# A decoder layer on eight cores: the recurrent branch's projection in plain float32 pairs of 64 columns, a ring of 13, and biases multiplied into PSUM

## What was changed

Projection and gates use plain float32, each 128 x 128 block of weights as two matmuls of 64 columns into the two halves of the partitions, straight from the ring tile, the gate buffer and `x_in`, which holds all of x; the split pieces and the window copy of x are gone. `xr` tiles are freed when TensorE has used them. The ring has 13 places throughout. Seven bias vectors' rows, before broadcast by DMA and added on VectorE, are now one table of 28 x 512; a 28 x 128 selection matrix times its rows opens each accumulation in PSUM. The sigmoids' tanh then reads PSUM directly, and the gate weights have two buffers.

```diff
-ROWS = ("b_cg", "b_ca", "b_grnn", "b_gconf", "b_out")
+WINDOWS = ("cg0", "ca0", "cg1", "ca1")
+SQUARES = ("grnn", "gconf", "cfo")
+BIAS_ROWS = 2 * len(WINDOWS) + 4 * len(SQUARES) + 8
+PICKS = [(n, "own") for n in WINDOWS] + [(n, b) for n in SQUARES for b in range(2)] + [("halo", k) for k in range(2)]
 
 LN_ROWS = ("g1", "be1", "g2", "be2", "g3", "be3")
 NLN = len(LN_ROWS)
 
 
-RING, MORE = 7, 6
-SLOTS_ALL = RING + MORE
+SLOTS_ALL = 13
...
-    order = [("xw", 0), ("xr", 0), ("xw", 1), ("xw", 2), ("xw", 3)]
+    order = [("xr", 0)]
...
-        ring = [sb(f"ring{i}", [P, D]) for i in range(RING)]
+        ring = [sb(f"ring{i}", [P, D]) for i in range(SLOTS_ALL)]
...
-        w_hi = [sb(f"w_hi{i}", [P, HALF], F32R, actx) for i in range(2)]
-        w_lo = [sb(f"w_lo{i}", [P, HALF], F32R, actx) for i in range(2)]
-        x_hi = sb("x_hi", [P, KC * SEQ], F32R, actx)
-        x_lo = sb("x_lo", [P, KC * SEQ], F32R, actx)
+        bias_rows = sb("bias_rows", [BIAS_ROWS, BANK], ctx=actx)
+        bias_pick = sb("bias_pick", [BIAS_ROWS, len(PICKS) * P], ctx=actx)
...
-        def load_row(eng, name, dst):
-
-            if name[:-1] in row_names:
-                src = dram["rows"][ROWS.index(name[:-1])]
-                k = int(name[-1])
-                for n, start, w in ((OWN, 0, BANK), (HALO, BANK, M)):
-                    for b in range(P // n):
-                        part = src[k * HALF + b * w:k * HALF + (b + 1) * w]
-                        eng.dma_start(dst[b * n:(b + 1) * n, start:start + w], part.unsqueeze(0).to_broadcast([n, w]))\
-                           .then_inc(row_in[name], 16)
-                return
-            src = dram["rows"][ROWS.index(name)]
-            for k in range(2):
-                eng.dma_start(dst[k * OWN:(k + 1) * OWN, :],
-                              src[k * HALF:(k + 1) * HALF].unsqueeze(0).to_broadcast([OWN, HALF]))\
-                   .then_inc(row_in[name], 16)
+            return x_in[:, (k + 1) * SEQ - OWN:(k + 1) * SEQ]
+
+        def xwin(k):
+
+            return x_in[:, (k + 1) * SEQ - WIN:(k + 1) * SEQ]
...
-                    if old is None:
-                        if place[t] >= RING:
-                            sp.wait_ge(xr_half, 2 * KC)
-                    elif old[0] == "xw":
-                        sp.wait_ge(x_lo_made, old[1] + 1)
-                        sp.wait_ge(x96_made, old[1] + 1)
-                    elif old[0] == "xr":
-                        sp.wait_ge(w_lo_made, 2 * old[1] + 2)
-                    else:
...
+                def load_x(q):
+                    sp.dma_start(x_in[:, q * D:(q + 1) * D], dram["xw"][q]).then_inc(x_in_at[q], 16)
+
+                load_x(0)
                 for t in order_a:
                     load(t)
-                    if t == ("xw", 3):
+                    if t == ("xr", 0):
+                        for q in range(1, 4):
+                            load_x(q)
                         sp.dma_start(vec[:, :], dram["vecs"]).then_inc(vec_in, 16)
+                        sp.dma_start(bias_rows[:, :], dram["bias_rows"]).then_inc(bias_in, 16)
+                        sp.dma_start(bias_pick[:, :], dram["bias_pick"]).then_inc(bias_in, 16)
                         sp.dma_start(mask[:, :], dram["mask"].to_broadcast([P, SEQ])).then_inc(mask_in, 16)
-                        sp.dma_start(gw[:, :], dram["gates_w"][0]).then_inc(gw_in, 16)
+                        sp.dma_start(gw[0][:, :], dram["gates_w"][0]).then_inc(gw_in[0], 16)
...
+                def bias(to, name, part, start=0):
+                    w = to.shape[-1]
+                    at_pick = PICKS.index((name, part)) * P
+                    pe.matmul(to, bias_pick[:, at_pick:at_pick + P], bias_rows[:, start:start + w], start=True, stop=False)
+
                 def square_tile(p, lhs, t, first, last, w=HALF):
 
                     in_ring(pe, t)
+                    if first and t[0] in SQUARES:
+                        for b in range(2):
+                            bias(psum[:, 2 * p + b, :], t[0], b)
+                        first = False
...
+                    if t[1] == 0:
+                        pe.wait_ge(bias_in, 32)
+                        bias(win_own[t[0][:2]], t[0], "own")
+                        bias(win_halo[t[0][:2]], "halo", int(t[0][2]), M * (t[0][:2] == "ca"))
...
-                def xr(c, s):
-
+                def xr(c):
+
+                    in_ring(pe, ("xr", c))
                     if c:
                         pe.wait_ge(V.sem, V.at(f"xp{c - 1}"))
-                    pe.wait_ge(w_lo_made, 2 * c + s + 1)
-                    for k in range(HK):
-                        kk = s * HK + k
+                    for k in range(KC):
                         if c == 0 and k % 4 == 0:
-                            pe.wait_ge(x_lo_made, kk // 4 + 1)
-                        wh, wl = w_hi[s][:, k * P:(k + 1) * P], w_lo[s][:, k * P:(k + 1) * P]
-                        xh, xl = x_hi[:, kk * SEQ:(kk + 1) * SEQ], x_lo[:, kk * SEQ:(kk + 1) * SEQ]
-                        pe.matmul(xr_bank, wh, xh, start=kk == 0, stop=False)
-                        pe.matmul(xr_bank, wh, xl, start=False, stop=False)
-                        ins = pe.matmul(xr_bank, wl, xh, start=False, stop=kk == KC - 1)
-                    ins.then_inc(xr_half, 1)
+                            pe.wait_ge(x_in_at[k // 4], 16)
+                        for j in range(2):
+                            ins = pe.matmul(xr_bank[j * OWN:(j + 1) * OWN, :],
+                                            tile(("xr", c))[:, k * P + j * OWN:k * P + (j + 1) * OWN],
+                                            x_in[:, k * SEQ:(k + 1) * SEQ], start=k == 0, stop=k == KC - 1)
+                    ins.then_inc(tile_used.sem, tile_used.mark(("xr", c)))
...
                 def lru_gates(c):
-                    pe.wait_ge(V.sem, V.at(f"gw_lo{c}"))
-                    pe.wait_ge(V.sem, V.at(f"xc_lo{c}"))
+                    pair_of = c // GATE_PAIR
+                    pe.wait_ge(gw_in[pair_of % 2], 16 * (pair_of // 2 + 1))
+                    pe.wait_ge(V.sem, V.at(f"conv{c}_3"))
                     if c:
                         pe.wait_ge(A.sem, A.at(f"thi{c - 1}"))
+                    start = c % GATE_PAIR * 2 * P
                     for j in range(2):
-                        wh, wl = gw_hi[:, j * P:(j + 1) * P], gw_lo[:, j * P:(j + 1) * P]
-                        pe.matmul(psum[:, 2 + j, :], wh, xc_hi[:, :], start=True, stop=False)
-                        pe.matmul(psum[:, 2 + j, :], wh, xc_lo[:, :], start=False, stop=False)
-                        ins = pe.matmul(psum[:, 2 + j, :], wl, xc_hi[:, :], start=False, stop=True)
+                        for h in range(2):
+                            w = gw[pair_of % 2][:, start + j * P + h * OWN:start + j * P + (h + 1) * OWN]
+                            ins = pe.matmul(psum[h * OWN:(h + 1) * OWN, 2 + j, :], w, xc[:, :], start=True, stop=True)
                     ins.then_inc(E.sem, E.mark(f"gates{c}"))
...
-                def w_los(c, s):
-                    dve.wait_ge(w_hi_made, 2 * c + s + 1)
-                    dve.tensor_tensor(w_lo[s][:, :], tile(("xr", c))[:, s * HALF:(s + 1) * HALF],
-                                      w_hi[s][:, :].bitcast(F32), ALU.subtract).then_inc(w_lo_made, 1)
...
-                        dve.tensor_tensor(t1[:, :], pair(2), xres[:, :], ALU.add).then_inc(V.sem, V.mark("grnn"))
...
-                    for n, to, row in (("cg", t1, xres), ("ca", t2, gfm)):
-                        dve.tensor_tensor(to[:, 0:BANK], win_own[n], row[:, 0:BANK], ALU.add)\
-                           .then_inc(V.sem, V.mark(f"{n}{k}_own"))
-                        dve.tensor_tensor(to[:, BANK:BANK + M], win_halo[n], row[:, BANK:BANK + M], ALU.add)\
-                           .then_inc(V.sem, V.mark(f"{n}{k}"))
-                    dve.wait_ge(V.sem, V.at(f"ca{k}"))
-                    dve.wait_ge(A.sem, A.at(f"th_c{k}"))
-                    dve.scalar_tensor_tensor(t2[:, 0:BANK + M], t1[:, 0:BANK + M], 1.0, t2[:, 0:BANK + M], ALU.add, ALU.mult)\
-                       .then_inc(V.sem, V.mark(f"c{k}"))
+                    for name, start, w, to in (("own", 0, BANK, win_own["ca"]), ("", BANK, M, win_halo["ca"])):
+                        dve.scalar_tensor_tensor(t2[:, start:start + w], t1[:, start:start + w], 1.0, to, ALU.add, ALU.mult)\
+                           .then_inc(V.sem, V.mark(f"c{k}{name}"))
...
-                    start = c % GATE_PAIR * 2 * P
-                    dve.wait_ge(A.sem, A.at(f"gw_hi{c}"))
-                    dve.tensor_tensor(gw_lo[:, :], gw[:, start:start + 2 * P], gw_hi[:, :].bitcast(F32), ALU.subtract)\
-                       .then_inc(V.sem, V.mark(f"gw_lo{c}"))
-                    dve.wait_ge(A.sem, A.at(f"xc_hi{c}"))
-                    dve.tensor_tensor(xc_lo[:, :], xc[:, :], xc_hi[:, :].bitcast(F32), ALU.subtract)\
-                       .then_inc(V.sem, V.mark(f"xc_lo{c}"))
...
```

(111 more changed lines are left out.)

61 lines of the change are left out of this document (11 added, 50 removed).

## What the kernel has to compute

```python
def _hybrid_mixer(x, w_in, b_in, ...):
    proj = x @ w_in + b_in                        # 2048 -> 6 x 2048
    xr, gr, ca, cg, g_rnn, g_conf = jnp.split(proj, IN_SPLITS, axis=-1)
    xr = _causal_dwconv(xr, rnn_conv_w, rnn_conv_b)            # 4 taps
    h = _rg_lru(xr, rnn_w_a, rnn_b_a, rnn_w_x, rnn_b_x, rnn_lambda)   # 16 blocks of 128, then a scan
    y_rnn = (h * jax.nn.gelu(gr)) @ w_rnn_out
    c = ca * jax.nn.sigmoid(cg)
    c = _causal_dwconv(c, conf_dw_w, conf_dw_b)                # 31 taps
    c = jax.nn.silu(_layer_norm(c, conf_ln_g, conf_ln_b))
    y_conf = c @ w_conf_out + b_conf_out
    merged = jax.nn.sigmoid(g_rnn) * y_rnn + jax.nn.sigmoid(g_conf) * y_conf
    return merged @ w_mix_out

def reference(x, mem, ...):
    mix = _hybrid_mixer(x, ...)
    x = _layer_norm(DN_ALPHA * x + mix, ln1_g, ln1_b)
    xa = _memory_cross_attention(x, mem, xa_w_q, xa_w_k, xa_w_v, xa_w_o)
    x = _layer_norm(DN_ALPHA * x + xa, ln2_g, ln2_b)
    ff = _peer(x, peer_w_q, peer_sub_keys, peer_u, peer_v)     # 128 expert rows a token, u and v
    return _layer_norm(DN_ALPHA * x + ff, ln3_g, ln3_b)
```

## Baseline

| | us |
|---|---|
| kernel, median of 3 runs (lowest to highest) | 1186.7 (1182.35 to 1187.36) |
| profiled execution, span of the slowest core | 1163.6 |
| the other cores' spans | from 1156.1 |
| PE busy in the span | 946.5 (81%) |
| DVE busy | 518.0 (45%) |
| ACT busy | 212.4 (18%) |
| DMA: bytes read and written, mean rate | 376.26 MB, 323 GB/s |
| shares of the chain that ended last | DMA 40%, PE 37%, DVE 12%, issue 7% |

### One profiled run, no edit

How to read it: one execution, slowest core, us unless ns; L and a number is a source line. 1 busy time by engine, 2 the same in 40 slices (tenths; PEclk the granted TensorE clock), 3 DMA queues, 4 the chain that set the end, 5 groups by cost and what they waited for, 6 DMA issues and landing times.

```text
span 1163.6 us, 11506 instructions; the slowest of 8 cores (1156.1 to 1163.6 us)
## 1 busy us (share of the span) xinstructions
PE 946.5 (81%) x4712; PEld 448.6 (39%) x4712; DVE 518.0 (45%) x899; ACT 212.4 (18%) x285; POOL 129.3 (11%) x148
## 2 busy tenths in 40 slices
PE   4799999999889999898679996825999768666665
PEld 3455455555445556333126531712434322111111
DVE  4334478778774743401001000489999870000001
ACT  4334133433234553300001100110000000000000
POOL 1000000000000000000000010042334322322310
PEclk9999999999999999898999999766555658999999
DMA  9998799999999989999999999899999999999996
GB/s 261 314 320 276 240 327 330 335 331 333 339 323 348 311 291 311 321 349 345 335 347 340 335 342 339 271 324 345 344 320 347 344 326 343 345 331 340 346 327 239
DMA packets 54852, 376.26 MB, mean 323 GB/s; under 512 B 6392, under 2 KB 7032, under 8 KB 10000
## 3 DMA queue, kind: packets, MB, share of 16 engines
q1 hardware_dynamic: 33328, 235.80, 60.4%
q0 software_dynamic: 18432, 134.23, 33.9%
q10 hardware_dynamic: 3040, 5.51, 1.8%
HBM read 373.94 MB, written 0.52 MB: 322 GB/s over the span
## 4 chain that ended last, share of the span: by engine, by line
DMA 40%; PE 37%; DVE 12%; issue 7%; ACT 3%; ACTq 1%; SPq 0%; POOL 0%; DVEq 0%; POOLq 0%
DMA ring<-d_peer_v,expert_rows 16%; PE psum L417 8%; DMA ring<-d_peer_u,expert_rows 6%; PE psum L460 4%; PE psum L461 4%; PE psum L462 4%; PE psum L430 4%; DMA ring<-d_cg 3%; DMA ring<-d_k 3%; DMA ring<-d_xo 3%; DMA ring<-d_q 3%; DMA ring<-d_mix 2%; PE psum L646 2%; DVE work L1407 2%; DMA ring<-d_rnn 2%
## 5 line engine op out<-in xcount | busy, mean ns | idle before, releaser
L767 PE MATMUL psum<-ring,act_spread 128*64 128x512 f32 x512 | 124.7, 612 | 64.5 <-DMA ring<-d_peer_v,expert_rows 64.5
L750 PE MATMUL psum<-x_rows,pick_row 128*128 128x512 f32 x256 | 140.9, 681 | 22.6 <-DVE work L1407 22.2
L1407 DVE SCALAR_TENSOR_TENSOR work<-ring,psum 128x1024 f32<-128x1024 f32 x128 | 148.0, 1218 | 13.1 <-DMA ring<-d_peer_u,expert_rows 11.5
L460 PE MATMUL psum<-x_hi,w_hi 128*128 128x512 f32 x256 | 103.1, 403 | 16.0 <-DVE w_lo L1008 14.1
L417 PE MATMUL psum<-ring,work 128*64 128x512 f32 x384 | 92.8, 622 | 25.4 <-DMA ring<-d_xo 10.7
L1246 DVE SCALAR_TENSOR_TENSOR residual<-residual,psum 128x1024 f32<-128x1024 f32 x3 | 3.7, 1221 | 244.8 <-PE psum L767 194.3
L461 PE MATMUL psum<-x_lo,w_hi 128*128 128x512 f32 x256 | 101.1, 395 | 0.0
L462 PE MATMUL psum<-x_hi,w_lo 128*128 128x512 f32 x256 | 101.0, 395 | 0.0
L750 PEld LDWEIGHTS psum<-x_rows,pick_row 128*128 128x128 f32 x256 | 62.4, 301 | 100.0 <-DVE work L1407 98.4
L417 PE MATMUL psum<-ring,x_window 128*64 128x512 f32 x384 | 87.5, 598 | 10.1 <-DMA ring<-d_gconf 6.3
L767 PEld LDWEIGHTS psum<-ring,act_spread 128*64 128x64 f32 x512 | 32.2, 138 | 157.5 <-DMA ring<-d_peer_v,expert_rows 109.0
(11 more groups left out here) (226 smaller groups left out, 1047.3 us busy)
## 6 DMA issues: line engine op xcount, KB each, us to landing
ring<-d_xr SPq DMA_DIRECT2D x16, 1024.0 KB, 14.6
ring<-d_cg SPq DMA_DIRECT2D x16, 1024.0 KB, 17.9
ring<-d_ca SPq DMA_DIRECT2D x16, 1024.0 KB, 13.9
ring<-d_gr SPq DMA_DIRECT2D x16, 1024.0 KB, 10.8
ring<-d_grnn SPq DMA_DIRECT2D x16, 1024.0 KB, 12.0
ring<-d_gconf SPq DMA_DIRECT2D x16, 1024.0 KB, 17.4
ring<-d_rnn SPq DMA_DIRECT2D x16, 1024.0 KB, 16.1
ring<-d_cfo SPq DMA_DIRECT2D x16, 1024.0 KB, 10.3
```

What stands on the lines that cost most here:

```text
L460: pe.matmul(xr_bank, wh, xh, start=kk == 0, stop=False)
L750: ins = pe.matmul(psum[:, 2 + 2 * (i % 3) + b, :], pick[:, t * QUAD:(t + PARTS) * QUAD], x_rows[:, k * HALF + b * BANK:k * HALF + (b + 1) ...
L767: ins = pe.matmul(psum[k * OWN:(k + 1) * OWN, b, :], spread[:, n * OWN:(n + 1) * OWN], ring[g % SLOTS_ALL][:, k * HALF + b * BANK:k * HALF ...
L1407: dve.scalar_tensor_tensor(junk[k][:, :], ring[t % SLOTS_ALL][:, k * HALF:(k + 1) * HALF], 1.0, pair(1 + i % 3), ALU.mult, ALU.mult, accum ...
```

## Measured

Change in run time: +1.9%.

| | before | after |
|---|---|---|
| runs, median of 4 (lowest to highest), us | 1187.0 (1182.4 to 1240.3) | 1218.8 (1205.8 to 1295.1) |
| ratio, 95% interval | | 1.0189 (1.0142 to 1.0236) |
| profiled execution: slowest core, fastest core, us | 1163.6, 1156.1 | 1204.0, 1185.4 |
| median of the eight cores' spans, us | 1159.2 | 1194.8 |
| DMA over the span | 376.3 MB, 323 GB/s | 373.4 MB, 310 GB/s |

The kernel became slower by 1.9%, 22 us; forecast were 1192 us with a range up to 1206.

A forecast was written before the change was run, and what follows sets the result against it. TensorE was taken to bound the kernel until the merge (+35 us, near 520), then DMA: 67 tiles x 3.10 = 208 us, last output tile about 728, 5 us later, nothing changed behind it; 1192 us, range 1177 to 1206.

The forecast's parts named there:

- TensorE's sum: Mixer until the branches merge: projections +48 us, gates +4, bias rows +11, less waits and opening; +35 us, merged near 520.
- 28 us of waits that would go: Mixer: waits for split weights and split convolution, 14.1 + 7.0 us, and some 7 us of opening would be gone.
- the 14.1 us put down to the split weights: TensorE's waits for the split weights before the merge, 14.1 us, counted as gone.
- The wait for the split convolution: TensorE's wait for the split convolution before the merge, 7.0 us, counted as gone.
- The ring of 13 lets the loads run ahead through the mixer, so at 520 it should hold 13 of the 16 mixing tiles.: Prefetch at the merge: 3 + 64 tiles left, 208 us, last output tile at about 728, 5 us later than before.
- TensorE's own work in between fits inside: From merge to last output-projection tile: TensorE's work, 76 us from the scores on, fits within the 208 us of loads.
- The counter-case: Mixer: VectorE and ScalarE, freed of splits, cut idle time, pairs overlap better; merge at about 505, stream 10 us earlier, 1177 us.

## Afterwards

### Why the prediction was wrong

The kernel was forecast at 1192 us, half a per cent slower, and came out 1.9% slower, ratio 1.0189 (1.0142 to 1.0236).

**Main cause.** TensorE bounds the mixer, and the projection of the recurrent branch costs it more in the new form: 16 pairs of 64-column plain float32 matmuls take 13.73 us, where 48 single-pass float32r matmuls took 11.10 us. Over 16 stages that is 42 us, of 53 us more TensorE work until the branches are merged (442 to 495 us busy, mean of the eight cores). The merge moved by 41 us (480.5 to 521.7), and the end followed by 36 (spans 1159.4 to 1195.0), because the loads for what comes next were held back until the last projection had ended and could win back only 7 us. (The timed runs say 22 us; the trace before was a short execution.) Each half was tested in the changed kernel. With a quarter of every projection left out, 55 us of TensorE's work, the four cores whose clock was full in the mixer ended 48 us sooner, and the time was 0.99 of the kernel before (0.9744 to 1.0049). With the load order alone altered they ended 26 us sooner (20 to 41 by core).

**TensorE's sum: near the mark by luck.** Forecast was a merge 35 us later: +48 us for the projections, +4 for the gates, +11 for the bias rows, together 63 us of work, less 28 us of waits that would go. It came 41 us later on average and 51 on core 0, but neither part was right. The work was 53 us: a pair cost 0.858 us, not the 0.90 of the square tiles, which had their start in the figure. TensorE's idle time until the merge fell by 12 us (38.3 to 26.5), not 28. Half of the 28 was misread: the 14.1 us put down to the split weights are one wait, that of the first matmul for the first tile, which also has to be split. It stayed, as it is mostly the load. Core 7 before and then after:

```profile
14.12 0.79 PE L460 MATMUL psum<-x_hi,w_hi 128*128 128x512 f32 x1 [14.12 <-DVE w_lo L1008]
```

```profile
12.37 15.39 PE L444 MATMUL psum<-x_in,ring 128*64 128x512 f32 x64 [12.37 <-DMA ring<-d_xr]
```

The wait for the split convolution, 7.0 us, did go. Waits for `grnn` and `gconf` tiles grew, from 6.6 to 11.8 us on core 0.

**The step that failed: "The ring of 13 lets the loads run ahead through the mixer, so at 520 it should hold 13 of the 16 mixing tiles."** This was to pay back 30 of the 35 us; it paid back 7 of 41. The step counted places and did not ask when each becomes free. The order of loads was left as it had been, with a stage's next projection tile third, though now nothing but the projection itself, last in the stage, frees it. Before, the split freed it early. So the DMA queue stood behind projections for 383 us, and two of the mixing tiles had been asked for at 488 us and the third at 509.1, right after the last projection ended. Thirteen had been asked for by the merge at 527.4, but eleven of them within the last 18 us: at the 3.1 us a tile that the stream needs, some 8 were in, an estimate, where 13 were forecast. The kernel before had also asked for 13 by its merge, all within 18 us, by the same estimate some 6 in; so the deeper ring gave about two tiles, and the way from the merge to the last output-projection tile became 7 us shorter (237.1 to 229.9, mean of the eight cores). That tile came 34 us later than before on average, 43 on core 0, not 5. With nothing altered but the load order, so that it is the order of use, ten mixing tiles had been asked for by the merge on core 0, from 472.7 us on. Its merge came at 506.5 us and that tile at 723.9, and the four cores at full clock ended 26 us sooner, 9 us above those of the kernel before. That is close to the 5 us that the prediction gave for the whole change: its sum was that of a kernel with another load order.

**"TensorE's own work in between fits inside".** It did in the changed kernel, where the chain waited 27 to 33 us for tiles of q, k and xo. With loads in the order of use it still did on the cores at full clock: from the merge to the last output-projection tile core 0 took 217.5 us, waiting for DMA, at a clock of 0.88 rising to 1.00. At a clock of 0.79 to 0.84 it did not: 2.12 us a tile instead of 1.79, no wait for DMA at all, and 229 us from merge to the end of that matrix. The prediction had no term for the clock.

**The counter-case** (idle time swept away, merge at 505) did not come to pass as the change stands. With the load order mended, the merge was at 506.5 on core 0, but there it was at 476.7 before, and the last output-projection tile still came 10 us later than before (723.9 against 713.9).

**What remains unsettled** is what mending the order is worth in timed runs (one run of 1182.9 us, the kernel before 1192.2 and 1200.5 beside it), and how much of the gain is the shorter hold and how much that the other tiles are loaded one place sooner. Two ring places set aside for the projection tiles were to tell these apart and could not: the load of such a tile still waited for a projection, and on the chip where this ran the clock fell to 0.8 on some cores (medians 1275.8 us, and 1265.6 for the changed kernel).

### What to carry to other kernels

A deeper ring is worth only what its load order lets it be: with loads issued in one order, ask for each buffer who frees it and whether that comes in the order of the loads; when a change alters who reads a tile last, the load order has to be looked at again. Price a matmul's replacement by the time from start to start over a whole block, and check first which engine bounds the stage: work taken off VectorE and ScalarE (125 us together here) bought 12 us of TensorE's idle time at most where TensorE was the limit. A wait that a trace puts down to one engine can be the opening load behind it: look at when it happens before counting it as gone. Places set aside for a tile do not help a queue in which that tile's own load has to wait. Compare traces core by core, and over all cores: core 0 alone said 48 us here, the mean of eight 36.

### What the runs showed of the hardware that was not expected

- In one execution (loads in the order of use), cores 0 and 1 of a die had a mean granted clock of 1.00 (2.4 GHz) from 600 to 640 us, cores 2 and 3 of it 0.81, each window counted from its core's own start; TensorE had been busy with few gaps before on all four. The Trainium skill, page TensorE: Matmul & The Clock Gate, section Seeing it yourself, tells of a peak-current limit that takes a die to 13/16 of the clock, 1.95 GHz. The trace agrees on the level, 0.81, but not on the reach: two cores of the die were at full clock, and on the other die too (6 and 7 at 1.00, 4 and 5 at 0.79 and 0.81).
- The clock of a TensorE without gaps can differ by a fifth. On one chip it was busy for all of 300 us (260 to 560) at 0.81 to 0.84 in the kernel with two places set aside; the changed kernel on the same chip and core was busy for all of the 80 us from 480 to 560 at 1.00. What decides it is not shown.
- At a granted clock of 1.00 a pair of 64-column plain float32 matmuls of 512 columns takes 0.858 us in a long row; three float32r matmuls of 128 columns for the same product take 0.69 us.
